# Background multiply-adds two to a step at the end of the feed-forward, and column sums and a bias wait moved into the next projection

## What was changed

In the feed-forward items 40 to 43 keep one step each (48 to 51), and items 44 to 55 go two to a step in steps 52 to 57, so that steps 58 to 63 have none; the load of item i + 2 is issued in the step of item i as before. In the projection the sixteen column sums of modulation vector 6 move from the front of TensorE's program to the start of piece 2, and VectorE's copy of their result to the end of its piece 2. TensorE's wait for the DMA of the bias row (and the lower bounds, on the same semaphore) moves from the front to the first matmul that reads the bias row, in piece 3.

```diff
-    two_ops, one_op = 24, 16
-    loads_at = {2 * y - 3: 16 + y for y in range(2, two_ops + 2)}
-    loads_at.update({2 * two_ops + y: 42 + y for y in range(one_op - 2)})
+    two_ops, first_one = 24, 40
+    ones_at = {48 + y: (first_one + y,) for y in range(4)}
+    ones_at.update({52 + y: (first_one + 4 + 2 * y, first_one + 5 + 2 * y) for y in range(6)})
+    loads_at = {2 * y - 3: (16 + y,) for y in range(2, two_ops + 2)}
+    loads_at.update({at: tuple(i + 2 for i in items if i + 2 < 56) for at, items in ones_at.items()})
...
-                if at in loads_at:
-                    bg.load(sp, loads_at[at])
+                for i in loads_at.get(at, ()):
+                    bg.load(sp, i)
...
-                elif at < 2 * two_ops + one_op:
-                    bg.op(dve, at - 8, 0)
+                for i in ones_at.get(at, ()):
+                    bg.op(dve, i, 0)
...
-            pe.wait_ge(lb_in, 32)
-            bg.sum(pe, 6, 0, 7, 0)
             for p in range(4 * units):
                 u, q = p // 4, p % 4
-                if p == 12:
+                if p == 2:
+                    bg.sum(pe, 6, 0, 7, 0)
+                elif p == 12:
                     bg.sum(pe, 7, 0, 7, bg.first_step[7])
...
                         if kind == "f_row" and c == KD - 1:
+                            if n == 0:
+                                pe.wait_ge(lb_in, 32)
...
             w.split_u_low(dve)
-            bg.take(dve, 6, 0, 7)
             dve.wait_ge(lb_row, 2)
...
                     w.split_low(dve, p + 2)
+                if p == 2:
+                    bg.take(dve, 6, 0, 7)
                 if p in items_at:
```

## The computation

```python
mod_l = (silu_c @ mod_w[i] + mod_b[i]).reshape(B, 1, N_MOD, D_MODEL)
mod_c = (silu_cc @ mod_w[i] + mod_b[i]).reshape(1, N_MOD, D_MODEL)
sh1, sc1, gt1, sh2, sc2, gt2 = [mod_l[:, :, s] for s in range(N_MOD)]
...
u_l = rmsnorm(lat, norm_g[i, 2]) * (1 + sc2) + sh2
lat = lat + gt2 * rmsnorm(swiglu(u_l, f_w_gu[j], f_w_down[j]), norm_g[i, 3])
...
# next layer, hgrn2_mixer
q, v, f_f, f_b, g = jnp.split(u @ w_in, [kw, kw + vw, 2 * kw + vw, 3 * kw + vw], axis=-1)
f = lbd + (1.0 - lbd) * jax.nn.sigmoid(f_pre.astype(F32) + bias.astype(F32))
```

## Where the time went without the edit

| | before |
| --- | --- |
| median of three runs | 2098.74 us |
| the profiled execution's own time | 2095.9 us |
| its span in the profile | 2094.2 us |
| mean granted TensorE clock | 0.94 of full speed |
| TensorE matmul busy | 1881.7 us (90%) |
| VectorE busy | 1424.4 us (68%) |
| ScalarE busy | 1029.7 us (49%) |
| background loads (512 KB), median from issue to landing | 4.0 us |
| 2 MB loads of the projection's weights, median | 9.3 us |

### Its profile

How to read it: one execution, slowest core, us unless ns; L and a number is a source line. 1 busy time by engine, 2 the same in 40 slices (tenths; PEclk the granted TensorE clock), 3 DMA queues, 4 the chain that set the end, 5 groups by cost and what they waited for, 6 DMA issues and landing times. The chain is left out here.

```text
span 2094.2 us, 25945 instructions
## 1 busy us (share of the span) xinstructions
PE 1881.7 (90%) x9774; PEld 1603.7 (77%) x9774; DVE 1424.4 (68%) x1523; ACT 1029.7 (49%) x1209; POOL 157.7 (8%) x137
## 2 busy tenths in 40 slices
PE   7989887689999996999966759999999999999996
PEld 2567665577887875887956649898989898989895
DVE  2595445455554456675468448988888888888887
ACT  3433243342222134322434337777676767676765
POOL 1242021000000000000057000000000000000000
PEclk9999888889999998999987869999999999999998
DMA  7444200234343543444400049999999999999994
GB/s 251 156 163 148 71 1 0 81 129 145 129 140 132 171 145 120 132 156 132 159 3 1 1 138 323 333 339 333 330 342 323 347 325 344 327 343 326 347 324 167
DMA packets 245889, 412.28 MB, mean 197 GB/s; under 512 B 7690, under 2 KB 161458, under 8 KB 245693
## 3 DMA queue, kind: packets, MB, share of 16 engines
q1 hardware_dynamic: 244472, 411.26, 57.3%
q10 hardware_dynamic: 1350, 0.11, 0.1%
HBM read 410.30 MB, written 1.05 MB: 196 GB/s over the span
## 5 line engine op out<-in xcount | busy, mean ns | idle before, releaser
L2442 DVE TENSOR_TENSOR w_low<-e_ring,w_high 128x1408 fp32r<-128x1408 f32 (+2 forms) x384 | 617.3, 1621 | 103.8 <-ACT w_high L2379 100.9
L2379 ACT ACTIVATE w_high<-e_ring 128x1408 fp32r<-128x1408 f32 (+2 forms) x384 | 528.7, 1382 | 216.0 <-PE ps L2292 213.3
L2290 PE MATMUL ps<-w_high,list_h 128*128 128x352 f32 x1024 | 338.4, 330 | 17.6 <-DVE w_low L2442 16.2
L2292 PE MATMUL ps<-w_high,list_l 128*128 128x352 f32 x1024 | 330.8, 323 | 0.0
L2291 PE MATMUL ps<-w_low,list_h 128*128 128x352 f32 x1024 | 329.6, 322 | 0.0
L2290 PEld LDWEIGHTS ps<-w_high,list_h 128*128 128x128 f32 x1024 | 193.0, 189 | 26.3 <-DVE w_low L2442 25.4
L1555 ACT ACTIVATE fw_high<-ring 128x1024 fp32r<-128x1024 f32 x62 | 65.7, 1060 | 263.7 <-PE ps L1484 191.7
L2291 PEld LDWEIGHTS ps<-w_low,list_h 128*128 128x128 f32 x1024 | 193.9, 189 | 0.3
L2292 PEld LDWEIGHTS ps<-w_high,list_l 128*128 128x128 f32 x1024 | 193.0, 188 | 0.0
L1606 DVE TENSOR_TENSOR fw_low<-ring,fw_high 128x1024 fp32r<-128x1024 f32 x62 | 76.0, 1225 | 167.4 <-ACT fw_high L1555 167.4
L1482 PE MATMUL ps<-u_high,fw_high 128*128 128x512 f32 x352 | 141.6, 402 | 6.9 <-DVE fw_low L1606 6.9
(11 more groups left out here) (393 smaller groups left out, 3543.4 us busy)
## 6 DMA issues: line engine op xcount, KB each, us to landing
e_ring<-in_e_w_gu_dram SPq DMA_DIRECT2D x128, 1408.0 KB, 7.9
e_ring<-in_e_w_down_dram SPq DMA_DIRECT2D x32, 1536.0 KB, 7.6
e_ring<-in_e_w_down_dram SPq DMA_DIRECT2D x32, 1280.0 KB, 7.9
bg_area<-in_mod_w_dram SPq DMA_DIRECT2D x72, 512.0 KB, 4.0
ring<-in_f_w_gu_dram SPq DMA_DIRECT2D x22, 1024.0 KB, 6.7
ring<-in_h_w_in_dram SPq DMA_DIRECT2D x10, 2048.0 KB, 9.3
ring<-in_m_w_in_dram SPq DMA_DIRECT2D x6, 2048.0 KB, 9.3
ring<-in_f_w_down_dram SPq DMA_DIRECT2D x5, 2048.0 KB, 8.1
```

What stands on the lines that cost most here:

```text
L2290: nc.tensor.matmul(out, high[:, f, :], w_high[:, c, :], start=(f == 0), stop=False)
L2292: last = nc.tensor.matmul(out, low[:, f, :], w_high[:, c, :], start=False, stop=(f == total - 1))
L2379: nc.scalar.activation(piece(k.w_high, p), raw(p), ACT.Copy).then_inc(S.high_done, 1)
L2442: nc.vector.tensor_tensor(piece(k.w_low, p), raw(p), piece(k.w_high, p).bitcast(F32), ALU.subtract).then_inc(S.low_done, 1)
```

## Measured

The edit hardly moved the run time (-0.31%).

The changed kernel takes 2086.69 us (median of 14 runs, 2082.34 to 2091.74). The kernel before, run beside it, takes 2093.20 us (median of 14 runs, 2089.37 to 2098.90; the three runs known ahead, around 2098.74, are among them). The ratio is 0.9969 with a 95% interval of 0.9958 to 0.9980: 6.5 us faster, between 4.2 and 8.8. Forecast were 6.2 us off the time before, from 2098.7 to 2092.5, with 2088.5 to 2096.8 as the range; the measured time lies under it.

A forecast was written before the change was run, and what follows sets the result against it. The path was taken as TensorE, then VectorE to ScalarE over four output tiles, then TensorE again. Tail 5.2 plus seam 1.8 less pairs 0.6 gave 6.4 us off 2098.7, 2092.3; predicted 2092.5 us, range 2088.5 to 2096.8.

The forecast's parts named there:

- The tail: End of the feed-forward: first output addition starts 4.7 us earlier, gate-product wait goes too; gain 5.2 us.
- TensorE's wait of 0.73 us for the gate product: Tail of the feed-forward: TensorE's wait behind another multiply-add was to go, part of the 5.2 us gain.
- The start of the projection: Seam: first projection product, held by the bounds' DMA and sixteen column sums, can start 5.2 us earlier.
- The sums: Projection: the moved column sums come back as a cost of 1.84 us at full clock.
- The clock: Projection start: 1.2 GHz stretch, some 6.5 us, is filled with products, costing about 1.5 us; seam gain 1.8 us.
- The pairs: Feed-forward, two loads a step: VectorE some 4 us late behind a 2 MB load, 3.1 us slack; 0.6 us lost.
- the starting point: Closing sum: the time before was taken as 2098.7 us, and 6.4 us subtracted to give 2092.3.
- The other side: Six double steps: second loads late, TensorE waits some 2 us each, clock falls; 2104 us; slower given 0.05.

## Afterwards

### Why the prediction was wrong in its time and nearly right in its gain

**The cause.** The change is 6.5 us faster (2086.69 against 2093.20 us, 4.2 to 8.8) because two DMAs no longer hold up the engines on the path. One is a 512 KB background load that sat in the queue among 2 MB weight units: its multiply-add waited 6.91 us and VectorE's additions of the last output tiles stood behind it. With that load alone moved ahead of the weight unit, and no multiply-add moved, the kernel took 2091.01 us against 2094.52, and the way from step 51 of the feed-forward (the last one ahead of the changed steps) to the barrier behind the feed-forward shrank from 99.6 to 95.0 us. The feed-forward part of the change alone took 2091.16, 3.4 us less. The other is the load of the lower bounds, for which TensorE waited at the front of the projection. The projection part alone took 2089.93, 4.6 us less, and the first product came 3.4 us after the barrier instead of 8.6. That it was the wait and not the column sums is shown by the changed kernel with the sums put back at the front and the wait left out there: its first product came 3.45 us after the barrier as well. The two parts sum to 8.0 us; the whole measured 6.5 and, a second time, 5.7, within the intervals.

**The tail.** It was forecast that the first output addition would start 4.7 us sooner, when TensorE has the tile, and that TensorE's wait of 0.73 us for the gate product would go. Both hold: the way from step 51 to the barrier fell by 5.5 us in the first profile, against 5.2 forecast (its two parts, 4.7 and 0.73, add up to 5.4), the gate wait is gone, and VectorE now idles 7.67 us ahead of that addition.

**The start of the projection.** It was forecast to come 5.2 us sooner: it came 8.63 - 3.44 = 5.2 us sooner. The sums came back for 1.84 us, as forecast.

**The clock, first term that was mis-sized.** 1.5 us were taken off because the low stretch was said to last some 6.5 us after TensorE starts, whatever runs in it, and to be filled with products. With the sums and the wait gone from the front, products ran at 1.2 GHz for 3.0, 3.6, 3.2 and 4.9 us in four profiles. With them at the front it was 3.4, 5.6 and 4.6 us of products in three, each behind 3.4 us of sums at the same clock. So nothing was lost, and the projection gained 3.7 us by the first profiles instead of 1.8. In all profiles the way from the barrier to the third background load of the projection is 31.2, 31.8 and 32.4 us with the wait at the front, and 27.5, 27.8, 28.4 and 27.6 with wait and sums moved: 4.0 us less in the mean. Without the 1.5 us the forecast would have had 3.4 here. The page TensorE: Matmul & The Clock Gate of the Trainium skill says under "What's actually happening" that "the default state is throttled, and activity releases the throttle"; the traces agree, the granted clock being 0.50 in the idle time ahead of the projection and rising some microseconds into the work. It also fell without a pause, in three of eight profiles, while TensorE ran 32 column sums back to back.

**The pairs, second term that was mis-sized.** With two multiply-adds to a step, two 512 KB loads a step are needed. Those behind the 2 MB weight unit sent in step 53 were said to make VectorE some 4 us late, of which 3.1 us is slack, so 0.6 us for TensorE (the difference of the two is 0.9). The mechanism is right, and the lateness was set too low. In three of four profiles of kernels with the pairs and this order of loads VectorE waited 5.3 to 5.7 us there, and TensorE 1.8 to 2.4 us for the weight pieces whose low parts VectorE then made late; in the fourth, the first profile of the change, it was 3.0 us and nothing. With the weight unit issued behind the two loads TensorE's wait was 0.5 us. The page DMA: Bandwidth & Descriptors of the Trainium skill, section "Queues, rings and completion order", says that each DMA engine takes the descriptors of a ring in order; the traces agree, since the same 512 KB land 4.0 us after issue in the median, and 10.8 us when issued 1.2 us behind a 2 MB unit.

The two misses cancel in part, and that is luck: the gain came out near its forecast with one term too dear and one too cheap. From step 51 to the barrier it is 99.6 and 99.2 us in two profiles with the feed-forward as before, and 94.1, 96.5, 96.9 and 96.3 in those four with the pairs, 3.4 us less in the mean. With the 4.0 us of the projection that makes 7.4, where 6.2 was forecast and 6.5 (4.2 to 8.8) measured.

**The step that failed.** It is the last line, the starting point: 6.2 us were taken off 2098.7 us, the median of three runs within 2.3 us, as if it were fixed. Over 14 runs the same kernel's median is 2093.20, with runs from 2089.37 to 2098.90, so the three were among the slowest; all but one of the other eleven lie under them. Why they lay so high is not shown. From 2093.2 the same 6.2 us give 2087.0. The profiled execution of before, at 2095.9 us, lay under all three and was a sign that the level wasn't settled. The range reached 4.0 us down from the forecast, and the level alone was off by 5.5.

**The other side.** The strongest way to a slower kernel was said to be that every pair comes late and TensorE waits some 2 us in each of six steps. It happened in two steps, for 1.8 to 2.4 us in all, and TensorE's clock stayed at full speed there (1.00 from 736 to 790 in every profile).

Not settled: why one execution of the changed program was spared that wait, and why the clock fell in the 32 column sums of step 50, ahead of anything changed, in some executions only. That fall made 3.2 us of the 13.6 by which the first profiles of the two kernels differ.

### What to carry to other kernels

A load that an off-path engine waits for is on the path when that engine has path work behind it in program order: look at the place of each small load in the queue against the big ones, since moving one issue by one line bought 3.5 us here. Before work is moved away from an engine's front, ask what it waits for there and whether the engine has anything else to do: the sixteen column sums did not delay the first product from the front once the wait ahead of them was gone. When the forecast gain is of the size of the spread between runs, take the range around the level from the spread that the runs and the profiled execution show together, and compare profiles stretch by stretch from a mark just ahead, not by their spans.

### What was not expected of the hardware

The time to full clock after a pause differed with what TensorE did first. With products from the start the granted clock went from 0.50 to 1.00 after 3.0, 3.6, 3.2 and 4.9 us in four profiles. With sixteen column sums first it rose later in all four, counted from the first sum: after 6.8 us in the kernel before (839.63 to 846.4), 9.0 with the feed-forward part alone, 8.0 with one load moved, and 7.8 with the sums back at the front (828.80 to 836.6, where the products' starts go from 0.43 to 0.23 us apart). The products then met 3.4, 5.6, 4.6 and 4.4 us of low clock all the same, so running sums in the idle time did not shorten it.

The clock also fell with no pause at all. In three of the eight profiles (the kernel before, the one with one load moved, and the one with the weight unit behind the loads) it went from 1.00 to 0.50 some 2.3 us into 32 column sums in step 50, with products at full speed right ahead, and stayed there for 6.8 us. The sums took 4.7 to 4.8 us there and 3.63 in the other five.

The same program lost 2.4 us to late loads in one execution and none in another, with issues at the same distance from step 51 (the 2 MB unit 12.14 and 12.13 us behind the split).
